# Front of a hybrid decoder layer: modulation, norms and index products by halves of the features

**Profile.** One profiled execution on the slowest core, in us unless ns is written; L12 is line 12 of the kernel. 1 busy time (PEld: TensorE's weight loads), 2 busy tenths in 40 slices (PEclk: granted clock), 3 DMA queues, 4 the chain that ended last, 5 costly groups with the idle time before them and its releaser, 6 DMA issues.

```text
span 1303.6 us, 25268 instructions
## 1 busy us (share of the span) xinstructions
PE 1263.4 (97%) x9537; PEld 1159.3 (89%) x9537; DVE 857.0 (66%) x1586; ACT 670.5 (51%) x1151; POOL 733.3 (56%) x473
## 2 busy tenths in 40 slices
PE   6899999999899999999999999999999999999998
PEld 4677999877766766999999999999999999999998
DVE  5777889889678848677973454555545553644595
ACT  5557988967777776455342343433334336211115
POOL 0242457990152103456587787887878857765620
PEclk8899999999899999999999999999999999999999
DMA  9722106542101127655322243523534268999633
GB/s 347 281 70 74 50 6 213 173 143 82 46 21 30 46 74 228 191 158 146 106 98 66 99 167 133 186 101 130 185 134 170 78 248 311 328 334 347 242 129 131
DMA packets 127274, 198.86 MB, mean 153 GB/s; under 512 B 16839, under 2 KB 100111, under 8 KB 116656
## 3 DMA queue, kind: packets, MB, share of 16 engines
q1 hardware_dynamic: 127008, 193.01, 43.0%
q10 hardware_dynamic: 144, 4.23, 0.8%
HBM read 144.07 MB, written 53.18 MB: 151 GB/s over the span
## 4 chain that ended last, share of the span: by engine, by line
PE 70%; DVE 8%; ACT 5%; POOLq 5%; POOL 3%; DVEq 2%; issue 2%; SPq 2%; ACTq 1%; DMA 1%
PE ps L3508 30%; PE ps L3528 15%; PE ps L3192 2%; PE ps L3206 2%; PE ps L3372 2%; ACT junk L1354 2%; PE ps L3374 2%; PE ps L3373 2%; PE ps L3181 1%; POOLq L1076 1%; DMA ada_shift<-in_ada_w 1%; DVE junk L2073 1%; PE ps L3182 1%; DVEq L2623 1%; PE ps L3325 1%
## 5 line engine op out<-in xcount | busy, mean ns | idle before, releaser
L3528 PE MATMUL ps<-input,down_H 128*128 128x258 f32 x1120 | 180.7, 283 | 1.5 <-DVE acc L2771 1.5
L3528 PEld LDWEIGHTS ps<-input,down_H 128*128 128x128 f32 x1120 | 154.5, 190 | 2.1 <-issue 1.1
L3508 PE MATMUL ps<-comb,opH 128*128 128x258 f32 x960 | 154.4, 283 | 0.0
L1170 POOL TENSOR_TENSOR opL<-wsum,opH 128x512 fp32r<-128x512 f32 x80 | 123.7, 1556 | 36.1 <-ACT opH L1690 32.7
L1690 ACT CAST opH<-wsum 128x512 fp32r<-128x512 f32 x80 | 49.6, 621 | 168.0 <-PE ps L3508 109.6
L3508 PEld LDWEIGHTS ps<-comb,opH 128*128 128x128 f32 x960 | 132.7, 190 | 0.0
L3508 PE MATMUL ps<-h2H,opH 128*128 128x258 f32 x640 | 129.0, 283 | 0.3 <-DVE h2L L2628 0.3
L3508 PE MATMUL ps<-h2H,opL 128*128 128x258 f32 x640 | 129.0, 283 | 0.0
L3508 PE MATMUL ps<-h2L,opH 128*128 128x258 f32 x640 | 128.6, 282 | 0.0
L1013 POOL TENSOR_TENSOR wL<-wraw,wH 128x1024 fp32r<-128x1024 f32 x28 | 70.1, 2504 | 86.9 <-ACT wH L1347 86.7
L2771 DVE TENSOR_TENSOR acc<-ps,acc 128x516 f32<-128x516 f32 x112 | 76.6, 694 | 61.7 <-PE ps L3528 61.2
(11 more groups left out here) (528 smaller groups left out, 3532.1 us busy)
## 6 DMA issues: line engine op xcount, KB each, us to landing
down_inputs<-staged SPq DMA_DIRECT2D x35, 1032.0 KB, 4.9
input<-down_inputs SPq DMA_DIRECT2D x35, 1032.0 KB, 7.1
adb<-in_ada_w SPq DMA_DIRECT2D x8, 2048.0 KB, 8.5
wraw<-in_w_out SPq DMA_DIRECT2D x24, 512.0 KB, 4.5
raw<-in_w_gate SPq DMA_DIRECT2D x10, 1024.0 KB, 6.5
raw<-in_w_up SPq DMA_DIRECT2D x10, 1024.0 KB, 5.2
down_block<-in_w_down SPq DMA_DIRECT2D x5, 2048.0 KB, 11.0
x_feature_major<-x0T ACTq DMA_DIRECT2D x1, 4128.0 KB, 15.2
```

The costliest lines, as they stand in the source:

```text
L1170: pool.tensor_tensor(opL[g % OPS][:], operand(v, p), opH[g % OPS][:].bitcast(F32), ALU.subtract).then_inc(s_wL, 1)
L3508: ins = mm(ps[:, sum_bank(v, p) + h, 0:HC], weight[s][:, k, :], token[:, k, h * HC:(h + 1) * HC], start=begins, stop=ends, skip_group_chec ...
L3528: ins = mm(ps[:, 2 * m + h, 0:HC], weight[:, f, cc], tok[:, f, part, h * HC:(h + 1) * HC], start=(f == 0 and weight is hi and part == 0), ...
```

**Timings so far.**

- time, median of 3 runs: 1306.44 us (1304.9 to 1308.1)
- profiled execution, its own time: 1305.35 us
- its span: 1303.6 us
- PE / DVE / ACT / POOL busy, share of the span: 97% / 66% / 51% / 56%
- core's DMA throughput, 20 to 30, 30 to 40, 40 to 50 us: 400, 382, 418 GB/s
- granted TensorE clock (share of full), 20 to 30, 30 to 40, 40 to 50, 50 to 60 us: 0.69, 0.83, 0.67, 0.99

**Reference program.**

```python
def rms_norm(x, g):
    xf = x.astype(jnp.float32)
    y = xf * lax.rsqrt(jnp.mean(xf * xf, axis=-1, keepdims=True) + EPS)
    return (y * g.astype(jnp.float32)).astype(x.dtype)

def modulate(h, shift, scale):
    return h * (1.0 + scale[:, None, :]) + shift[:, None, :]
...
def hybrid_layer(x, c, pos, conv_buf, h0, past, lw):
    bsz, t = x.shape[:2]
    mod = jax.nn.silu(c) @ lw['ada_w'] + lw['ada_b']
    sh1, sc1, g1, sh2, sc2, g2 = jnp.split(mod, 6, axis=-1)
    h = modulate(rms_norm(x, lw['ln1_g']), sh1, sc1)
    xr, gr, q, k, v, iq, ik, iw = jnp.split(h @ lw['w_in'], _split_points(), axis=-1)
...
        out_b = sparse_attend(q, iq, iw, pos, k_all, v_all, ik_all, k_pos, topk)
    mix = jnp.concatenate([rms_norm(out_a, lw['gn_lru_g']), rms_norm(out_b, lw['gn_att_g'])], axis=-1) @ lw['w_out']
    x = x + g1[:, None, :] * mix
    h2 = modulate(rms_norm(x, lw['ln2_g']), sh2, sc2)
    ff = (jax.nn.silu(h2 @ lw['w_gate']) * (h2 @ lw['w_up'])) @ lw['w_down']
    x = x + g2[:, None, :] * ff
```

**Change tried.** The front goes by halves of the features. The four modulation parts are loaded in the order scale of blocks 0 to 3, shift of blocks 0 to 3, then scale and shift of blocks 4 to 7, with the first two of the three loads of index weights between the pairs. The roots are spread in two halves of the tokens (two diagonals, two products). VectorE scales blocks 0 to 3, splits the first index weights, scales blocks 4 to 7, makes gains of blocks 0 to 3 and normalises eight half blocks; then gains of blocks 4 to 7 and the other eight. TensorE makes the modulation products of blocks 4 to 7 and their columns between the index products of blocks 0 to 3. Token tile 4 joins the interleaved products, the decoded tokens come in one run in the middle, and the store of the transposed input is issued after the eighth half block.

```diff
@@ -128,9 +128,12 @@
 INPUTS = (1, 5, 2, 3, 6, 7, 4)
 ADA = 12
 ADA_1 = 4
-ADA_ORDER = (2, 3, 0, 1) + tuple(range(4, ADA))
+ADA_ORDER = (2, 0, 3, 1) + tuple(range(4, ADA))
+ADA_BANK = (3, 4, 4, 6)
+COLUMN_BANK = (5, 0, 7, 6)
 HT = T // 2
 ACT_NORM = (1, 4, 6)
+NORM_ORDER = [(hf, k0 + k) for k0 in (0, KH) for hf in range(2) for k in range(KH)]
 
 
 NG = NTT * NKV
@@ -201,7 +204,12 @@
 
 def norm_count(m):
 
-    return sum(q % KD not in ACT_NORM for q in range(m + 1))
+    return sum(k not in ACT_NORM for _, k in NORM_ORDER[:m + 1])
+
+
+def normed_place(m):
+
+    return m + 1 if m < KD else m + 2
 
 
 def qkv_bit(n):
@@ -290,7 +298,8 @@
         x0T = at("x0T", [P, KD, NTOK], RING)
 
         xhat = at("xhat", [P, KD, NTOK], RH)
-        adaS = [at("ada_scale", [P, KD, 1024], RP), at("ada_shift", [P, KD, 1024], RH + KD * NTOK * 4)]
+        adaS = [at(f"ada_part{j}", [P, KD, 512], off) for j, off in
+                enumerate((RP, RH + KD * NTOK * 4, RP + 16384, RH + KD * NTOK * 4 + KH * NTOK * 4))]
         dg = at("dg", [P, ALLT, P], RP + 32768)
         tt = [at(f"tt{i}", [P, HT], RP + 2048 * i) for i in range(4)]
         mrow = [at(f"mrow{i}", [P, 512], Q5 + 8192 + 2048 * i) for i in range(2)]
...
@@ -687,13 +697,22 @@
                          a["state_conv"][0].rearrange("b i (c f) -> (b i c) f", f=P)).then_inc(s_small, 16)
             sp.dma_start(grow[0:1, 0:HD], a["q_norm_g"]).then_inc(s_small, 16)
             sp.dma_start(grow[0:1, HD:2 * HD], a["k_norm_g"]).then_inc(s_small, 16)
-            for q in range(2):
-                sp.dma_start(adaS[0][:, 4 * q:4 * q + 4, :], ada_src[:, 4 * q:4 * q + 4, 1024:2048]).then_inc(s_ada[q], 16)
-            sp.dma_start(adaS[1][:, :, 0:512], ada_src[:, :, 0:512]).then_inc(s_ada[2], 16)
-            sp.dma_start(adaS[1][:, 0:4, 512:1024], ada_src[:, 0:4, 512:1024]).then_inc(s_ada[3], 16)
-            sp.dma_start(adaS[1][:, 4:8, 512:1024], ada_src[:, 4:8, 512:1024]).then_inc(s_dve, 16)
-            for ready, (k0, k1) in zip((s_craw[0], s_dat, s_dex), INDEX_PARTS):
+            def load_modulation(j, ready, k0=0, k1=KD):
+                c0 = 512 * ADA_ORDER[j]
+                sp.dma_start(adaS[j][:, k0:k1, :], ada_src[:, k0:k1, c0:c0 + 512]).then_inc(ready, 16)
+
+            def load_index(part, ready):
+                k0, k1 = INDEX_PARTS[part]
                 sp.dma_start(craw[0][:, k0:k1, :], in_src[:, k0:k1, CHUNKS[0][0]:CHUNKS[0][0] + IQK]).then_inc(ready, 16)
+
+            load_modulation(0, s_ada[0])
+            load_modulation(1, s_ada[1])
+            load_index(0, s_craw[0])
+            load_index(1, s_dat)
+            load_modulation(2, s_ada[2])
+            load_modulation(3, s_ada[3], 0, KH)
+            load_modulation(3, s_dve, KH, KD)
+            load_index(2, s_dex)
             load_chunk(1)
 
             def index_pages(b):
@@ -1220,7 +1239,7 @@
                 act.wait_ge(s_adp, j + 1)
                 if j >= 2:
                     act.wait_ge(s_modk, j - 1)
-                nc.scalar.copy(rows[j % 2][:], ps[:, 3 + j % 2, :]).then_inc(s_row, 1)
+                nc.scalar.copy(rows[j % 2][:], ps[:, ADA_BANK[j], :]).then_inc(s_row, 1)
 
             def index_high(i):
                 k0, k1 = INDEX_PARTS[i]
@@ -1233,25 +1252,21 @@
 
             ada_row(0, mrow)
             ada_row(1, mrow)
-            ada_row(2, mrow)
-            ada_row(3, mrow)
             index_high(0)
             index_high(1)
-            act.wait_ge(s_xtv, 2 * NTT)
-            act.wait_ge(s_mte, 1)
-            act.dma_start(spill, x0T[:]).then_inc(s_spill, 16)
-
-            act.wait_ge(s_t, 1)
+
             def normed_high(m):
-                hf, k = m // KD, m % KD
+                hf, k = NORM_ORDER[m]
                 tok = slice(hf * HT, (hf + 1) * HT)
+                gained = 1 if m < KD else 2
                 if k in ACT_NORM:
+                    act.wait_ge(s_t, gained + norm_count(m - 1 if m % KD else KD * (m // KD) - 1))
                     if m >= 4:
-                        act.wait_ge(s_l, m - 2)
+                        act.wait_ge(s_l, normed_place(m - 4))
                     A(tt[m % 4][:], xhat[:, k, tok], ACT.Identity, bias=mod[:, k, 0:1], scale=g1p[:, k, 0:1])
                     act.drain()
                 else:
-                    act.wait_ge(s_t, norm_count(m) + 1)
+                    act.wait_ge(s_t, gained + norm_count(m))
                 nc.scalar.copy(hH[:, k, tok], tt[m % 4][:]).then_inc(s_h, 1)
 
             def index_evac(n):
@@ -1285,12 +1300,20 @@
                     A(relu[g % 2][:, 0:w], ps[:, b0:b1, :].rearrange("p b n -> p (b n)")[:, 0:w],
                       ACT.Relu).then_inc(s_re, 1)
 
-            normed_high(0)
+            for m in range(5):
+                normed_high(m)
+            ada_row(2, mrow)
+            for m in range(5, 7):
+                normed_high(m)
+            ada_row(3, mrow)
+            normed_high(7)
+            index_high(2)
+            act.wait_ge(s_xtv, 2 * NTT)
+            act.wait_ge(s_mte, 1)
+            act.dma_start(spill, x0T[:]).then_inc(s_spill, 16)
             act.wait_ge(s_gn, 1)
             nc.scalar.copy(hH[:, :, T:NTOK], samp[:]).then_inc(s_h, 1)
-            normed_high(1)
-            index_high(2)
-            for m in range(2, 2 * KD):
+            for m in range(KD, 2 * KD):
                 normed_high(m)
             act.wait_ge(s_clr, 2)
             for n in range(5):
@@ -1895,15 +1918,18 @@
             dve.wait_ge(s_rt, 1)
             V.reciprocal(ssq[:], ssq[:])
             dve.drain()
-            V.tensor_tensor(dg[:], ident.unsqueeze(1).to_broadcast([P, ALLT, P]),
-                            ssq[:].unsqueeze(2).to_broadcast([P, ALLT, P]), ALU.mult).then_inc(s_dg, 1)
-            dve.wait_ge(s_rb, 1)
-            for k in range(KD):
-                V.tensor_tensor(xhat[:, k, 0:T].rearrange("p (b n) -> p b n", b=2),
-                                x0T[:, k, 0:T].rearrange("p (b n) -> p b n", b=2), ps[:, 0:2, :], ALU.mult)
-            V.tensor_tensor(samp[:], x0T[:, :, T:NTOK], ps[:, 2, 0:NB].unsqueeze(1).to_broadcast([P, KD, NB]), ALU.mult)
-            dve.drain()
-
+            def diagonals(t0, t1):
+                n = t1 - t0
+                return V.tensor_tensor(dg[:, t0:t1], ident.unsqueeze(1).to_broadcast([P, n, P]),
+                                       ssq[:, t0:t1].unsqueeze(2).to_broadcast([P, n, P]), ALU.mult)
+
+            def scaled_blocks(hf, k0):
+                for k in range(k0, k0 + KH):
+                    tok = slice(hf * HT, (hf + 1) * HT)
+                    V.tensor_tensor(xhat[:, k, tok], x0T[:, k, tok], ps[:, 6 + hf, :], ALU.mult)
+
+            diagonals(0, KH).then_inc(s_fdg, 1)
+            diagonals(KH, ALLT).then_inc(s_dg, 1)
             e_, z_ = sp2[:, 0, :], sp2[:, 1, :]
             dve.wait_ge(s_exl, 1)
             V.tensor_scalar(z_, e_, 2.0, None, ALU.add)
@@ -1912,22 +1938,29 @@
             dve.drain()
             V.tensor_tensor(z_, z_, e_, ALU.mult)
             dve.drain().then_inc(s_lam, 1)
+            dve.wait_ge(s_frb, 1)
+            scaled_blocks(0, 0)
+            dve.wait_ge(s_rb, 1)
+            scaled_blocks(1, 0)
+            V.tensor_tensor(samp[:], x0T[:, :, T:NTOK], ps[:, 2, 0:NB].unsqueeze(1).to_broadcast([P, KD, NB]), ALU.mult)
+            V.memset(iqk[:, NTT, :], 0.0)
+            V.memset(cnt[:], 0.0)
+            V.memset(iqb[:], 0.0)
+            dve.drain().then_inc(s_clr, 1)
 
             def modulation(g0, bank, ready):
                 dve.wait_ge(s_modk, ready)
-                V.tensor_tensor(mod[:, g0:g0 + KD, :], ps[:, bank, g0 * (1 + NB):(g0 + KD) * (1 + NB)]
+                V.tensor_tensor(mod[:, g0:g0 + KH, :], ps[:, bank, g0 * (1 + NB):(g0 + KH) * (1 + NB)]
                                 .rearrange("p (g b) -> p g b", b=1 + NB),
-                                vec[:, V_ADA + g0:V_ADA + g0 + KD].unsqueeze(2)
-                                .to_broadcast([P, KD, 1 + NB]), ALU.add)
+                                vec[:, V_ADA + g0:V_ADA + g0 + KH].unsqueeze(2)
+                                .to_broadcast([P, KH, 1 + NB]), ALU.add)
                 dve.drain()
 
-            modulation(KD, 6, 2)
-
-            def gains(row, scale_at):
-                V.tensor_scalar(g1p[:], mod[:, scale_at:scale_at + KD, :], 1.0, None, ALU.add)
+            def gains(row, scale_at, k0=0, k1=KD):
+                V.tensor_scalar(g1p[:, k0:k1], mod[:, scale_at + k0:scale_at + k1, :], 1.0, None, ALU.add)
                 dve.drain()
-                V.tensor_tensor(g1p[:], g1p[:], vec[:, row:row + KD].unsqueeze(2).to_broadcast([P, KD, 1 + NB]),
-                                ALU.mult)
+                V.tensor_tensor(g1p[:, k0:k1], g1p[:, k0:k1],
+                                vec[:, row + k0:row + k1].unsqueeze(2).to_broadcast([P, k1 - k0, 1 + NB]), ALU.mult)
                 dve.drain()
 
             def index_low(i):
@@ -1936,44 +1969,50 @@
```

(152 more changed lines are left out.)

**Effect.** About level: a run takes 0.48% more time than it did.

| | before | after |
|---|---|---|
| median | 1306.44 us (5 runs, 1304.9 to 1309.46) | 1313.35 us (5 runs, 1309.82 to 1315.29) |
| profiled execution, its span | 1305.35, 1303.6 us | 1309.82, 1307.9 us |

The ratio is 1.0048, with a 95% interval of 1.0037 to 1.0060: 4.8 to 7.8 us slower. The profiled execution of after is the least of its five.

A forecast was written before the change was run, and what follows sets the result against it. TensorE was taken as bound by a serial front, then by index products: 40.6 + 24.7 (168 products) + cold start 2.3 + modulation 3 + gap 2 + transposes 0.9 is 73.5 us against 73.1, so 1306.8 us, range 1303.2 to 1310.6.

The forecast's parts named there:

- the first index product comes 4.1 us earlier: At the front, VectorE's first normalised block near 38.5 us would let TensorE's first index product start near 40.6 us.
- two products with their row copies and columns cost some 3 us between index products: In TensorE's index stage, two modulation products with row copies and columns would take some 3 us at full clock.
- the products start at half clock once, for 2.3 us: At the start of the index products, a cold start is paid as before, 0.27 us apart then 0.147: 2.3 us.
- the middle costs 2 us of idle TensorE: Before block 4, VectorE's columns, four small steps, sample rows and last index weights would leave TensorE without work 2 us.
- a delay of this stage goes straight into the total: From index stage to whole kernel: stage end 73.5 us against 73.1, no gain; kernel predicted at 1306.8 us.

**Why the prediction was wrong.**

The forecast was no change, 1306.8 us with a range to 1310.6; measured was 1313.35 us. The main cause: TensorE takes its work in order, and the modulation of blocks 4 to 7 now stands between its index products. It took 5.64 us there, and the waits that it brought added a gap of 2.51 us and a second stretch at half clock. With most of that modulation moved ahead of them, into 8.3 us in which TensorE had been idle, and its row copies moved with it, the front by halves took 1304.43 us (0.9984 of before, 0.9975 to 0.9994). The index stage, from the first index product to the query transposes of the decoded tokens, fell from 37.69 to 28.68 us (28.34 us before the change). The halving is not what costs; the place of the second half's modulation, with its row copies, is.

- **That the first index product comes 4.1 us earlier** held: 40.60 against 44.76 us, and 40.81 us in a second trace.
- **That two products with their row copies and columns cost some 3 us between index products** was the step that failed: the mechanism was right, the size was not. They took 5.64 us, 3.84 for the products and 1.80 for the columns. The prediction started from half a product, 1.06 us, and showed no working. Four halves at that price are 4.2 us even without the columns, so 3 us at full clock comes out only if 1.06 us was taken for a price at half clock. It was not, as the stretch of that half product in the kernel before shows (columns: length, busy time of PE, PEld, DVE, ACT, POOL, granted clock, DMA share, GB/s):

```profile
39.00:40.10 1.10, 1.01 (x9) 0.18 (x9) 0.00 (x0) 0.00 (x0) 0.62 (x3) 1.00 1.07 369
```

The clock was 1.00 already, though the ten microseconds around it show 0.83, so 1.06 us was the low price. A whole product took 1.92 us at a granted clock of 1.00, and in a run in which TensorE had idled 2.32 us before it, 3.61 us in a stretch at 0.54.

- **That the products start at half clock once, for 2.3 us**, was too simple. In the first trace ten products ran 0.27 us apart at the start (about 1.2 us lost against 0.149 us), and twelve more behind the gap in the middle (about 1.5 us), where the forecast had no such term: 2.7 us in all. In a second trace of the same kernel the stretches were 5.5 and 5.7 us long instead of 2.8 and 3.2, and the stage 2.3 us longer.
- **That the middle costs 2 us of idle TensorE** was nearly right in size (2.51 us), and the last index weights that the forecast named for it took 1.51 us there. What it left out is that ScalarE also works in order: it stood 3.21 and 4.23 us at the copies of the modulation rows, and VectorE waited over 4 us twice behind it, so that VectorE was late in the middle. With the modulation and its copies moved, the gap was 0.43 us with the weights still in it. With those weights alone split earlier, the gap was 1.31 us, the clock stayed at 1.00, and the stage was 2.64 us shorter, yet still 6.7 us longer than before; that kernel took 1313.25 us, no less. So the gap and the clock behind it are the smaller part.
- **That a delay of this stage goes straight into the total** (the forecast has 0.4 us in both) nearly held: 5.19 us at the end of the index products were 5.19 us at the next projection, 47 us later, and 4.4 us at the last group of down products.

The sum with measured terms: 40.60 + 168 products at 0.149 us (25.0) + modulation 5.64 + gap 2.51 + half clock 2.7 + key-page transposes 0.8 is 77.3 us; the remaining 1.0 us to 78.29 lies in restarts, such as 0.26 us from the start of the first product after the modulation to that of the next. The forecast had the stage end at 73.5 us; of the 4.8 us between, 2.6 are the modulation, 1.0 the restarts, 0.5 the gap and 0.4 the half clock. This trace is of the fastest of five executions, 1309.82 us. What the median adds to it is known only in part: in a second trace the half clock took 2.3 us more, and about 3 us behind the stage were not traced to a cause.

The later store of the transposed input was not what delayed the stage: issued at 54.44 us, it took 12.2 us to land (66.6 us), and GpSimd, which waits for it, began at 72.44 us on VectorE's rotation.

The Trainium skill, page "TensorE: Matmul & The Clock Gate", section "The mechanism", says that matmuls start and end strictly in program order. The traces agree: the low part of block 2, the last that its products wait for, was made by 43.31 us, and its products began at 47.50 us, behind a modulation product. The same page, section "What's actually happening", says that the number of slow matmuls at the start of a kernel differs from run to run of the same kernel. The two traces show the like at the start of this stage, with 10 and about 20.

**What to carry to other kernels.**

Starting a stage earlier gained nothing here, because the work it skipped was put back into the same in-order queue inside that stage. Put such work into idle time that the early start leaves, here the 8.3 us before the first product. Before a duration is scaled by the clock, read the granted clock of its own stretch, not of the ten microseconds around it. A copy that waits for TensorE, placed in ScalarE's queue ahead of ready work, also holds up the engine that feeds on that work, here VectorE for 4.05 and 4.11 us.

**What the runs showed of the hardware.**

- After 2.51 us of idle TensorE in the middle of the stage the granted clock was 0.50 from 60.6 us, 0.9 us after work resumed, in one execution, and from the first product on (61.15 us) in another, after 2.52 us; after 1.31 us in the run with the earlier weights it stayed at 1.00.
- The slow stretch at the start of the same stage of the same kernel lasted 2.8 us in one execution and 5.5 us in another, with the same 8.37 and 8.38 us of idle time ahead of it.
- With modulation columns ending 0.2 us before the first index product (40.51 + 1.05 us, then 41.76 us) the index products ran at full clock from the first on.
